# A decoder layer on eight cores: the scans run without the first modulation's shift, and the front is laid out anew

### What is the reference?

```python
D_MODEL, BATCH, SEQ = 2048, 4, 2048      # SSM_WIDTH = POOL_WIDTH = 1024, D_FF = 8192

def _modulate(x, shift, scale):
    return _layernorm(x) * (1.0 + scale) + shift

def _s5_branch(u, ...):                  # 64 groups of 16 channels, 64 complex states each
    ...
    # xs[t] = a * xs[t-1] + B u[t]
    _, _, xs_re, xs_im = lax.associative_scan(combine, (a_re, a_im, bu_re, bu_im), axis=1)
    y = (einsum(xs_re, c_re) - einsum(xs_im, c_im) + d_skip * uf)
    z = gelu(y)
    return (z @ w_val) * sigmoid(z @ w_gate)

def _hybrid_mixer(h, w_in, ...):
    proj = h @ w_in                      # u_ssm 1024, u_pool 1024, g_a 2048, g_b 2048 columns
    ...
    merged = sigmoid(g_a) * _s5_branch(u_ssm) + sigmoid(g_b) * _pool_branch(u_pool)
    return merged @ w_out

def reference(x, c, w_ada, b_ada, ...):
    mod = (silu(c) @ w_ada + b_ada)[:, None, :]
    sh1, sc1, g1, sh2, sc2, g2 = split(mod, 6)
    h = _modulate(x, sh1, sc1)
    x = _layernorm(ALPHA * x + g1 * _hybrid_mixer(h, ...), ln1_g, ln1_b)
    h = _modulate(x, sh2, sc2)
    return _layernorm(ALPHA * x + g2 * (square(relu(h @ w_ff1)) @ w_ff2), ln2_g, ln2_b)
```

### Which lines change?

The first modulation is split. Its scale stays in front (four `ada` blocks); its shift comes later in eight blocks of 1 MB (`sh`). The transposed tiles are multiplied by the scale alone, so both projections of the recurrence and all scans run without the shift. The shift's part of the input is the same for every token: its projection is one row `k` per weight block, and the recurrence's answer to it is a steady state `alp`, less a transient that is put into the start state of the own half; the steady output is added by one more matmul in each `y` bank. The pool and gate projections need the full input, so the shift is added to HT after the last `uo`.

Around it: `wu` is let go by `par_used`; x passes through four buffers and not two; the previous half's transposed tiles take 16 KB and not 32 (two rounds of four); the order of projections, transposes and turns is new; ScalarE takes all own transposes and the scale of own tiles 4 to 7; six pool input projections instead of three run among the scans, each with a buffer of its own; the pooled projections run among `val`/`gate` and `ga` of block 0; all eight `adac` blocks are in the merge; and the load order of the merge is ga, gb, po, g1, glu, adac, adac, where the first po waits for `pw` 7.

```diff
 
 
...
-    order = [(("ada", i), "bc"[i % 2]) for i in range(8)] + [(("wu", 0), "a"), (("wu", 1), "b")]
-    order += [(("adac", 0), "a"), (("wq", 0), "a"), (("adac", 1), "b"), (("wq", 1), "b")]
-    order += [(("glu", 0), "c"), (("ga", 0), "d"), (("wpool",), "p"), (("po", 0), "a"), (("gb", 0), "b")]
-    order += [(("g1", 0), "c"), (("glu", 1), "d"), (("adac", 2), "c"), (("adac", 3), "c")]
-    order += [(("ga", 1), "a"), (("gb", 1), "b"), (("po", 1), "c"), (("g1", 1), "d"), (("glu", 2), "a"), (("adac", 4), "d"), (("adac", 5), "d")]
-    order += [(("ga", 2), "b"), (("gb", 2), "c"), (("po", 2), "d"), (("g1", 2), "a"), (("glu", 3), "b"), (("adac", 6), "a"), (("adac", 7), "a")]
-    order += [(("ga", 3), "c"), (("gb", 3), "d"), (("po", 3), "a"), (("g1", 3), "b"), (("wo", 0), "e")]
-    order += [(("wo", 1), "c"), (("wo", 2), "b"), (("wo", 3), "a")]
+    order = [(("ada", i), "bd"[i % 2]) for i in range(4)] + [(("wu", 0), "a"), (("wu", 1), "b")]
+    order += [(("sh", i), "xy"[i % 2]) for i in range(8)]
+    order += [(("wq", 0), "a"), (("wq", 1), "b"), (("wpool",), "p"), (("glu", 0), "a")]
+    for mb in range(4):
+        one, two = ("a", "d") if mb % 2 == 0 else ("d", "a")
+        order += [(("ga", mb), two), (("gb", mb), "b"), (("po", mb), "c"), (("g1", mb), one)]
+        if mb < 3:
+            order += [(("glu", mb + 1), two)]
+        order += [(("adac", 2 * mb), one), (("adac", 2 * mb + 1), one)]
+    order += [(("wo", 0), "e"), (("wo", 1), "a"), (("wo", 2), "b"), (("wo", 3), "c")]
...
-        got[name] = (slot, reach[slot], holder.get(slot))
+        before = holder.get(slot)
+        if name in (("sh", 0), ("sh", 1)):
+            before = ("ada", 3)
+        if name == ("ga", 0):
+            before = None
+        got[name] = (slot, reach[slot], before)
...
     if kind == "wu":
-        return ("uo", name[1], 7)
+        return ("uo", 1, 7) if name[1] else ("k", 0)
...
-            def ada(n):
-                w = loaded(t, "ada", n)
-                b = claim("adaq", n // 2) if n % 2 == 0 else at["adaq", n // 2][0]
-                columns(b, 4 * (n % 2), w).then_inc(ada_half if n % 2 == 0 else bank_full[b], 1)
+            def ada(q):
+                w = loaded(t, "ada", q)
+                b = claim("adaq", q)
+                columns(b, 0, w).then_inc(bank_full[b], 1)
+
+            def sh(i_):
+                w = loaded(t, "sh", i_)
+                b = claim("sh", i_)
+                columns(b, 0, w, 2).then_inc(bank_full[b], 1)
...
             t.wait_ge(crep_rdy, 1)
             ada(0)
-            ada(1)
-            ada(2)
             t.wait_ge(ident_ld, 32)
             trp(0)
             trp(1)
-            ada(3)
+            ada(1)
             trp(2)
             trp(3)
+            ada(2)
+            ada(3)
             t.wait_ge(r_rdy, 1)
             for r in range(2):
                 for g8 in range(4):
...
-            ada(4)
-            trp(4)
-            trp(5)
-            ada(5)
-            trp(6)
-            trp(7)
-            ada(6)
-            ada(7)
...
-                    i = t.matmul(fb(b), lhsT=NP[:, j, kc, :], rhs=w[:, kc, :], start=(kc == 0), stop=(kc == 15))
+                    if (n2, kc) == (0, 0) and j in (4, 6):
+                        t.wait_ge(hp_rdy, 3 + j // 2)
+                    i = t.matmul(fb(b), lhsT=NP[:, j % 4, kc, :], rhs=w[:, kc, :], start=(kc == 0), stop=(kc == 15))
...
+            def shift_row(n2):
+
+                w = loaded(t, "wu", n2)
+                b = claim("k", n2)
+                for kc in range(16):
+                    if n2 == 0 and kc % 2 == 0:
+                        t.wait_ge(shb_rdy, kc // 2 + 1)
+                    i = t.matmul(fb(b), lhsT=shb[:, kc:kc + 1].broadcast_to([128, 128]), rhs=w[:, kc, :], start=(kc == 0), stop=(kc == 15))
+                i.then_inc(bank_full[b], 1)
...
-            for k in range(8):
-                u_prev(0, k)
-                if k in (4, 6):
-                    tro(k // 2 - 2)
+            for j in range(4):
+                u_prev(0, j)
+            u_prev(1, 0)
+            u_prev(1, 1)
+            trp(4)
+            trp(5)
+            u_prev(1, 2)
+            u_prev(1, 3)
+            trp(6)
+            trp(7)
+            sh(0)
+            for j in range(4, 8):
+                u_prev(0, j)
+            tro(0)
+            u_prev(1, 4)
+            tro(1)
+            tro(2)
+            tro(3)
             u_turned(0)
             u_turned(1)
             scan_in(0)
 
-            u_prev(1, 0)
+            u_prev(1, 5)
             scan_in(1)
-            tro(2)
-            u_prev(1, 1)
             u_turned(2)
...
+            sh(2)
             scan_in(3)
-            tro(4)
-            u_prev(1, 5)
-            u_prev(1, 6)
-            tro(5)
-            u_prev(1, 7)
+            tro(6)
+
             u_turned(4)
-
+            u_own(0, 0)
+            tro(7)
             scan_in(4)
-            tro(6)
-            u_own(0, 0)
+            u_own(0, 1)
...
+            u_own(0, 6)
+            u_own(0, 7)
+            scan_in(7)
+            sh(6)
+            u_turned(8)
+            u_own(1, 0)
+            u_turned(9)
+            u_own(1, 1)
+            u_own(1, 2)
+            sh(7)
+            shift_row(0)
+            scan_in(8)
+            u_own(1, 3)
+            shift_row(1)
+
+            full(t, "sh", 7)
             for i_ in range(4):
                 tsb(i_)
-            u_own(0, 4)
-            u_turned(7)
-
-            u_own(0, 5)
-            scan_in(7)
+            u_own(1, 4)
+            u_own(1, 5)
             for i_ in range(4, 8):
                 tsb(i_)
-            u_own(0, 6)
-            u_own(0, 7)
-            u_turned(8)
-
-            scan_in(8)
-            u_own(1, 0)
-            u_own(1, 1)
-            u_turned(9)
+            u_own(1, 6)
+            u_own(1, 7)
...
-                if n < 10:
-                    for j in range(3 * n - 22, 3 * n - 19):
-                        u_own(1, j)
-                if n in (9, 11):
-                    adac(n // 2 - 4)
...
+                    t.wait_ge(yb_rdy, b8 // 4 + 1)
+                    t.matmul(fb(b), lhsT=onesb[pr, :], rhs=yb[pr, 4 * b8:4 * b8 + 4, :].unsqueeze(2).broadcast_to([64, 4, 8, 16]), start=True, stop=False)
...
-                        t.matmul(fb(b)[:, cols], lhsT=ug[n % 3][:, 2 * gi + g2, :], rhs=Tsb[:, 4 * b8 + gi, g2, :], start=True, stop=False)
...
-            for k8 in range(3, 8):
-                pool_in(k8)
-                if k8 >= 3 and k8 % 2:
-                    pooled_projection(k8 // 2 - 1)
+            pool_in(6)
+            pool_in(7)
...
-                    if mb == 0 and i == 1:
-                        pooled_projection(3)
-                if mb:
-                    adac(2 * mb + 1)
+                    if mb == 0 and i in (1, 4):
+                        pooled_projection(i // 4)
...
+                    if mb == 0 and i in (1, 6):
+                        pooled_projection(2 + i // 6)
+                if mb == 0:
+                    t.wait_ge(crep_rdy, 2)
                 ada_row("g1", mb)
...
-                    if mb < 3 and i == 5:
-                        adac(2 * mb + 2)
+                    if i in (3, 7):
+                        adac(2 * mb + i // 4)
...
+            step(v.tensor_tensor(out=Pre, in0=Mag[:, :, 0:16], in1=Cn[:, :, 0:16], op=ALU.mult))
+            step(v.tensor_tensor(out=Pim, in0=Mag[:, :, 0:16], in1=Sn[:, :, 0:16], op=ALU.mult))
+            step(v.tensor_tensor(out=wfl[:, 0, :], in0=Mag[:, :, 16], in1=Cn[:, :, 16], op=ALU.mult))
+            dv(v.tensor_tensor(out=wfl[:, 1, :], in0=Mag[:, :, 16], in1=Sn[:, :, 16], op=ALU.mult))
+            step(v.tensor_scalar(out=wfl[:, 1, :], in0=wfl[:, 1, :], scalar1=flag, scalar2=None, op0=ALU.mult))
+            dv(v.tensor_scalar(out=wfl[:, 0, :], in0=wfl[:, 0, :], scalar1=-1.0, scalar2=flag, op0=ALU.add, op1=ALU.mult))
+            step(v.tensor_scalar(out=wfl[:, 0, :], in0=wfl[:, 0, :], scalar1=1.0, scalar2=None, op0=ALU.add))
...
+            step(v.scalar_tensor_tensor(out=gre, in0=lr, scalar=-1.0, in1=rden, op0=ALU.mult, op1=ALU.mult))
+            dv(v.tensor_tensor(out=gim, in0=li, in1=rden, op=ALU.mult))
+            step(v.tensor_tensor(out=T1, in0=bre, in1=k16(gre), op=ALU.mult))
+            dv(v.tensor_tensor(out=T2, in0=bim, in1=k16(gim), op=ALU.mult))
+            dv(v.tensor_tensor(out=ecm[:, 0], in0=T1, in1=T2, op=ALU.subtract))
+            step(v.tensor_tensor(out=T1, in0=bre, in1=k16(gim), op=ALU.mult))
+            dv(v.tensor_tensor(out=T2, in0=bim, in1=k16(gre), op=ALU.mult))
+            dv(v.tensor_tensor(out=ecm[:, 1], in0=T1, in1=T2, op=ALU.add))
+            v.wait_ge(ident_ld, 32)
+            v.tensor_tensor(out=msk[:], in0=identb[:, 0:16], in1=identb[:, 64:80], op=ALU.add).then_inc(par_used, 1)
...
+            def shift(i_):
+                b = full(v, "sh", i_)
+                part = slice(2 * i_, 2 * i_ + 2)
```

(287 more changed lines are left out.)

407 lines of the change are left out of this document (211 added, 196 removed).

### What does the profiler show before the change?

One profiled execution on the slowest core, in us unless ns is written; L12 is line 12 of the kernel. 1 busy time (PEld: TensorE's weight loads), 2 busy tenths in 40 slices (PEclk: granted clock), 3 DMA queues, 4 the chain that ended last, 5 costly groups with the idle time before them and its releaser, 6 DMA issues.

```text
span 1974.0 us, 24898 instructions; the slowest of 8 cores (1951.8 to 1974.0 us)
## 1 busy us (share of the span) xinstructions
PE 1750.4 (89%) x9716; PEld 832.7 (42%) x9716; DVE 750.7 (38%) x1219; ACT 483.7 (25%) x671; POOL 61.3 (3%) x87
## 2 busy tenths in 40 slices
PE   0337769786999999999999999999999999999996
PEld 0333433442444444444444444444444444444443
DVE  6673765565622121212586003410143003310178
ACT  2353352332311111110265320023100330023111
POOL 0000000000000000000000000000000000000000
PEclk9958867687999999999999999999999999999998
DMA  9996202436357777796708578533444334443632
GB/s 190 207 168 151 86 1 43 69 60 101 81 86 135 130 128 134 128 166 129 226 1 150 97 127 147 100 64 65 85 86 82 60 72 86 86 73 63 117 131 86
DMA packets 47953, 207.15 MB, mean 105 GB/s; under 512 B 2144, under 2 KB 2400, under 8 KB 42976
## 3 DMA queue, kind: packets, MB, share of 16 engines
q0 software_dynamic: 41648, 164.21, 49.0%
q1 hardware_dynamic: 6192, 41.36, 5.9%
HBM read 361.37 MB, written 8.39 MB: 187 GB/s over the span
## 4 chain that ended last, share of the span: by engine, by line
PE 74%; DMA 11%; DVE 8%; issue 3%; ACT 3%; DVEq 0%; POOL 0%; ACTq 0%; POOLq 0%; SPq 0%
PE bank L491 49%; PE bank L797 19%; DMA s_arena<-w_ada 4%; DMA s_arena<-w_out 2%; PE bank L774 1%; PE bank L572 1%; DMA s_arena<-x_prev 1%; DMA s_arena<-w_in 1%; DMA s_arena<-w_pool 1%; DVE s_arena L1570 1%; DMA s_arena<-w_ff 1%; DMA s_arena<-x_own 1%; PE bank L498 1%; PE bank L520 1%; DVE s_arena L1283 1%
## 5 line engine op out<-in xcount | busy, mean ns | idle before, releaser
L491 PE MATMUL bank<-s_arena 128*128 128x512 bf16 x4384 | 976.2, 385 | 20.9 <-DMA s_arena<-w_pool 10.9
L491 PEld LDWEIGHTS bank<-s_arena 128*128 128x128 bf16 x4384 | 432.8, 99 | 550.9 <-issue 71.9
L797 PE MATMUL bank<-s_arena 128*128 128x512 bf16 x2048 | 442.8, 379 | 0.0
L797 PEld LDWEIGHTS bank<-s_arena 128*128 128x128 bf16 x2048 | 200.4, 98 | 241.6
L1106 ACT ACTIVATE s_cdb<-bank 128x512 f32<-128x512 f32 x128 | 76.3, 596 | 608.2 <-PE bank L491 608.1
L1543 DVE TENSOR_TENSOR s_arena<-bank,s_arena 128x512 f32<-128x512 f32 x96 | 66.4, 692 | 410.8 <-PE bank L797 410.8
L1026 ACT ACTIVATE s_arena<-bank 128x512 f32<-128x512 f32 x96 | 57.3, 597 | 346.5 <-PE bank L491 346.5
L774 PE MATMUL bank<-s_arena 128*128 128x512 bf16 x512 | 112.0, 379 | 2.9 <-DMA s_arena<-w_out 2.1
L498 PE MATMUL bank<-s_crep,s_arena 128*128 128x1 bf16 x1024 | 28.9, 164 | 73.0 <-DMA s_arena<-w_ada 73.0
L1108 ACT ACTIVATE s_arena<-s_cdb 128x512 bf16<-128x512 f32 x128 | 80.5, 629 | 12.1 <-ACT s_cdb L1106 0.4
L774 PEld LDWEIGHTS bank<-s_arena 128*128 128x128 bf16 x512 | 49.7, 98 | 62.3 <-issue 3.9
(11 more groups left out here) (201 smaller groups left out, 1105.1 us busy)
## 6 DMA issues: line engine op xcount, KB each, us to landing
s_arena<-w_ff POOLq DMA_DIRECT2D x32, 2048.0 KB, 15.1
s_arena<-w_ada POOLq DMA_DIRECT2D x24, 2048.0 KB, 21.3
s_arena<-w_in POOLq DMA_DIRECT2D x12, 2048.0 KB, 22.6
s_arena<-x_own SPq DMA_DIRECT2D x16, 1024.0 KB, 7.9
s_arena<-x_prev SPq DMA_DIRECT2D x8, 1024.0 KB, 12.4
s_arena<-w_glu POOLq DMA_DIRECT2D x4, 2048.0 KB, 17.6
s_arena<-w_out POOLq DMA_DIRECT2D x4, 2048.0 KB, 29.5
out<-s_arena SPq DMA_DIRECT2D x7, 1024.0 KB, 3.9
```

The source lines that it names most:

```text
L491: i = t.matmul(fb(b)[:, 0:cols], lhsT=lhs(kc), rhs=rhs(kc), start=(kc == 0), stop=(kc == n - 1))
L797: i = t.matmul(fb(b), lhsT=aT(f)[:, j * 128:(j + 1) * 128], rhs=w[:, f, :], start=(f == 0), stop=(f == 15))
```

### How fast was the old version?

| | before |
|---|---|
| median of 3 runs | 1981.89 us (1981.34 to 1984.82) |
| profiled execution, its own time | 1975.57 us |
| span of the slowest core in it | 1974.0 us (cores 1951.8 to 1974.0) |
| TensorE matmul busy | 1750.4 us (89%) |
| VectorE busy | 750.7 us (38%) |
| ScalarE busy | 483.7 us (25%) |
| HBM read | 361.37 MB, 187 GB/s over the span |

### Faster or slower?

The kernel now needs 1.5% more time.

The changed kernel is slower: median 2018.72 us against 1983.36 us for the kernel before, ratio 1.0149, 95% interval 1.0117 to 1.0181. Measured a second time it took 1999.07 us against 1972.25 us, ratio 1.0137 (1.0122 to 1.0152). Medians are of all executions; the ratios leave out those in which a whole die ran at a lower clock, as in one of the changed kernel, of 2294.03 us, where four cores show a granted clock of 0.80. The forecast was 1933 us, in a range of 1900 to 1962 us.

What follows compares the result with a forecast made beforehand. TensorE was taken to wait for data in the front and be nearly full from 550 us on, so the front decides: -46 - 15 - 15 + 10 + 15 + 3 = -48 us, giving 1933 us, range 1900 to 1962 us.

Steps and rivals of the forecast that it cites:

- The sum for the front: Before the merge: earlier projection -46, removed waits -15, pool projections moved into the scans -15, added TensorE work +10 us.
- The further steps: Front, after the earlier first projection: -15 us for waits, -15 for moved pool projections, +10 for added matmuls.
- the waits for a late modulation block and for the pooling weights that go away: Front: waits of 9.0 and 10.9 us go away; 15 of these 19.9 us credited.
- three pool projections that move among the scans: Front: three projections, 7 us each, move from behind the scans into TensorE's gaps there; 15 us gained.
- 10 us of new matmuls: TensorE gains the two shift rows and the steady-state matmuls; an estimate of 10 us added.
- The path that the prediction gave for it: Front: first projection waits for its weights, landing at 156 us; 8 MB less ahead saves 42 us, start near 110.
- The price of the merge: Merge: a new gate-row wait of some 15 us and about 3 us for late blocks.
- the new wait for the first gate row: Merge: the row loads behind pool output weights; 21 us of loading against about 4 us of matmuls, some 15 us waited.
- late blocks: Merge: blocks that land late add about 3 us.
- leaves most of the work behind 550 us alone: From 550 us on: TensorE nearly full, 1398 of 1424 us, and most of that work unchanged.
- The way to the other side that the prediction named: Slower ending: VectorE becomes the front's chain, 15 us gate-row wait recurs in four merge blocks; about 2010 us, slower 0.10.

Runs made afterwards that it cites:

- the single moves of loads: Changed kernel with only the first gate row earlier, only two output blocks earlier, or only second modulation ahead of GLU: medians 1993.98, 2000.6, 1982.17 us.

### Why was the prediction wrong?

The main cause of the outcome: in the changed kernel weights reach TensorE too late in the merge and in the output projection. It waits 23.1 + 12.0 + 28.1 = 63 us for them on one core, where the kernel before waited 2.1 us in the same stages. The first gate row and the output weights are late because they stand in GpSimd's program behind loads that wait for their slots; the second-modulation blocks are late because a GLU block goes out just ahead of them and TensorE now needs them after 96 matmuls and not 144. With the gate row and two output blocks issued earlier and the GLU blocks put behind, with the same bytes and the same matmuls, the kernel took 1948.8 us and not 2018.72 us (1999.07 us in a second measurement), a ratio of 0.9866 (0.9805 to 0.9926) to the kernel before instead of 1.0149.

**The sum for the front came out, in part by luck.** The prediction let the first projection start near 110 us instead of 157, 46 us earlier, since four modulation blocks of 2 MB stand ahead of it and not eight. It started at 101.5 us, 55.6 earlier. The further steps were the waits for a late modulation block and for the pooling weights that go away, three pool projections that move among the scans, and 10 us of new matmuls. They were put at -20 us and gave -9.3, of which 5 us are no gain: 24 matmuls of pooled projections, of 0.22 us each, which had run before the merge, now run in it. So two misses of about 10 us cancelled, and -66 us were forecast and -64.9 measured up to the first `val` eviction. The scans were not shortened: from the first projection to the last own scan the changed kernel takes 320 us, against 297 before.

That the four blocks fewer are the cause was tested: with the four scale blocks loaded and multiplied twice, ahead of the first projection and on top of the moved loads, that projection fell back to 154.5 us, near the 157.1 of the kernel before, and the kernel to 2005.04 us, 56 us over the same kernel without them. The path that the prediction gave for it, the first projection waiting for its own weights, is not what the changed kernel shows. There the last scale block lands at 87.4 us, small products follow, and the projection then starts without a wait for its weights.

**The price of the merge was the step that failed, by its size.** The prediction saw the new wait for the first gate row, behind the pool output weights and the last pooled projection, and put it at 15 us; it was 23.1 us. It had the DMA engines bring 190 GB/s; from 520 to 540 us, in that wait, they brought 160. The prediction gave "about 3 us" for late blocks; the second-modulation blocks cost 12.0 us, as one lands 26.4 us after its issue, behind a GLU block, with about 20 us of matmuls to cover it. The load order is not new: in the kernel before such a block also followed a GLU block and took 24.4 us, but TensorE had 31 us of matmuls before it needed it. With 5 us of moved pooled projections, 1.6 us for one more modulation block and some 6 us in which matmuls behind the waits ran at the lower clock, that makes about 48 of the 49.9 us by which the merge grew, where 18 were forecast.

**The output projection was left out altogether.** The prediction said that the change leaves most of the work behind 550 us alone. The matmuls there, yes; but not their loads. In the kernel before, the first two output blocks are issued at 859.9 and 886.1 us, on core 3; in the changed one no output block is issued before the last second-modulation block, at 895 us, when the merge is about to end. The stretch from the end of the merge to the MLP grew by 33.5 us: 26 in waits for these weights, 1.6 for the eighth second-modulation block, the rest largely with TensorE at the lower clock between the waits (64 matmuls took 15.9 us there and 14.0 us once the waits were over). Nothing of this was in the sum, although the order of the loads stood in the diff: -48 us forecast, -64.9 + 49.9 + 33.5 + 1.2 = +19.7 us measured on this core.

**The way to the other side that the prediction named was not the one taken.** It had VectorE become the chain of the front, so that the early weights give nothing, and the wait for a gate row recur in every merge block. The first `val` eviction came 64.9 us earlier, and the gate row was late in block 0 alone. What recurred was the second-modulation block, in blocks 1 and 2.

**What stays.** With the loads so moved the kernel is 1.3% faster than the one before by the ratio, where the forecast was 2.4%. The pooled projections and the two modulation blocks still add to the merge and behind it. A wait of 6.5 us stays in block 0, where the pool output weights are issued at 515.0 us, behind the wait for the last pooled projection, and land 11.7 us later. The output projection still waits 14.0 us: its last two blocks are issued at 881 and 883 us, at the end of the merge, when their slots come free, and they land after 25.2 and 45.8 us. SyncE issues four tiles of x and the norm's two parameters at 884 to 887 us, 6 MB beside the 4 MB of the two blocks, and from 881 to 929 us the DMA engines were busy for 0.92 of the time and moved 219 GB/s. At that rate the 10 MB take about 46 us, by estimate, so there the bytes largely fill the time; whether the wait goes when x is loaded later was not tried. The Trainium skill says, in "DMA: Bandwidth & Descriptors", section "Issuing engines are not separate DMA queues", that DMAs started by different engines run on the same 16 DMA engines and interleave. The landing times agree with it: beside SyncE's tiles the later output block took 45.8 us, and in the changed kernel a 2 MB block with nothing beside it took 15.3 us.

TensorE's clock loss can be read in the changed kernel: in the merge's stretch with the waits the granted clock was 0.94, in the kernel before 1.00. At the wait for the gate row, from 520 to 540 us, TensorE ran nothing and the clock stood at 0.50, its lower level of 1.2 GHz; the following 20 us, with TensorE busy again, have 0.91 granted. The Trainium skill's page "TensorE: Matmul & The Clock Gate", section "What's actually happening", calls the throttled state the default, which activity releases; the trace agrees in this stretch. At the start of the kernel the rows read 1.00 up to 82 us, even from 10 to 30 us, where TensorE ran nothing. The matmuls do not bear that out: 16 transposes took 1.86 us at 52 us and 1.06 us at 1006 us, so the figure of the first stretch is not to be relied on.

### What carries over to other kernels?

When one engine issues all weight loads in program order, read a new load order against the waits in it: for each load ask what its predecessors wait for, not only when its own slot is free. Here the first gate row went out 28 us after its slot was free, behind another load's wait of 58 us. Ask also which load the DMA engines carry first: a block behind another 2 MB landed in 26.4 us, the same block ahead of it in 18.1, and the one needed first should go first. Moves of both kinds, together, turned +1.5% into -1.3%. When a use moves forward in the program, its load has less work to cover it, though its order is unchanged. And follow a changed load order to the first stage behind the change: here the output projection, whose code had not changed, lost 33 us.

### What did the runs show of the hardware?

In the profiled execution of the changed kernel cores 0 and 1 took 2007.2 and 2017.0 us and the other six 1986.1 to 1994.6, with the same program and nearly the same waits (22.5 + 11.3 us in the merge on core 1, 23.1 + 12.0 on core 3). The difference is in the clock. Core 1 and core 3, from 460 to 520 us:

```profile
460.00:520.00 60.00, 60.00 (x230) 24.80 (x229) 39.18 (x39) 16.11 (x26) 0.00 (x0) 0.81 0.23 36
```

```profile
460.00:520.00 60.00, 57.12 (x264) 25.53 (x262) 41.12 (x42) 18.55 (x32) 2.20 (x3) 1.00 0.28 50
```

Core 1 was granted 0.81 and completed 230 matmuls in the time in which core 3, at 1.00, completed 264 and had gone idle. Core 0 shows 0.81 as well, core 2 1.00. The Trainium skill's page "TensorE: Matmul & The Clock Gate", section "Seeing it yourself", tells of a peak-current limit at 13/16 of the clock that takes a whole die; in this execution it was two cores of a die's four, and here the measurement decides. In another execution of the same kernel, of 2294.03 us, all four cores of the other die show 0.80, as the page tells. What sets it off in two cores was not tried; it makes one execution of the same kernel some 20 us longer than another (2018.84 and 1999.17 us), as much as each of the single moves of loads gained.
